# One decoder layer on eight cores: a value projection moved ahead of the queries, a rotation on one engine, a head norm in two passes

## The chip, the cores and the metric

The kernel runs on the 8 cores of one Trainium2 chip. Each core makes 128 of the 1024 token rows of the output, and the cores exchange nothing. The metric is device time in microseconds, that of the slowest core. A core has TensorE (PE, matmuls and transposes into PSUM, eight banks of 512 columns), VectorE (DVE), ScalarE (ACT), GpSimd (POOL), and SyncE (SP), which here issues every DMA.

## The reference, cut to what matters

A decoder layer in fp32: two token mixers from one projection of x (stick-breaking attention and retention with rotated keys and queries), merged by gates, then memory cross-attention and a SwiGLU feed-forward, each followed by a layer norm.

```python
h = x @ w_in[l]
sb_q, sb_k, sb_v = ...        # 8 heads x 64
r_q = rotary(...); r_k = rotary(...)      # 4 heads x 128
r_v, r_g = ...                # 4 heads x 256
# stick-breaking, per head, s < t:
z = q @ k.T / 8
w[t, s] = sigmoid(z[t, s]) * prod_{s<j<t} (1 - sigmoid(z[t, j]))
y_sb = (w @ sb_v) @ w_sb_o
# retention: o_n = sum_{m<=n} gamma_h^(n-m) (q_n . k_m) v_m
ret = head_norm(retention(r_q, r_k, r_v))
y_ret = (silu(r_g) * ret) @ w_ret_o
mix = (gate0 * y_sb + gate1 * y_ret) @ w_mix_o
```

## The kernel before

Every product is made in three matmuls from numbers that are split into a high and a low part (`triple`: high x high, high x low, low x high). Weights stream in as chunks of 128 x 1024 (512 KB) in the order of the list `ITEMS`. For each chunk SP loads the raw numbers, ACT copies the high part (L916, a ring of six, `w_hi`), and DVE subtracts it for the low part (L1105, `lo_first`, `lo_gates` and others). A raw slot is used again when PE has consumed its chunk, nine to twelve chunks later. All engines have an order written out by hand, and wait for each other on counting semaphores.

The stages on PE, in order: the retention keys of all 8 token tiles in two passes of four tiles (banks 0 to 3, then 4 to 7); the projections of the queries of both mixers (`queries`, banks 0 and 1) and of the retention gate (`ret_g`, banks 2 and 3), 8 chunks each; three groups of transposes; eight rounds that weigh tokens by rotated keys (`kd_hi`, `kd_lo`), make the gates and the retention's state and values; the keys of the first stick-breaking pair; the retention's output (`ret`); the stick-breaking values of all tiles (`sb_v`, 192 matmuls, all eight banks); and then a loop over four head pairs.

Rotation of keys, before: for each tile DVE scales the keys by their decay from PSUM into SBUF (`copy_keys`, L1129), multiplies by the cosines (L1143), POOL multiplies by the sines in two halves (L470), and DVE joins them in two halves (L1148, L1149). The rotated keys are then split: high part on ACT (L925), low part on DVE (L1136).

Pair loop, round p. PE makes logits of pair p (12 matmuls, L481 with `sk`, `sbq`), then the keys of pair p + 1 (`stick_keys`, 48 matmuls in two halves), within whose second half it transposes the weights of both heads of pair p (L524 with `beta`), and then the weighted values (16 matmuls, `stick_values`, L481 with `wT`, `v_parts`). DVE and ACT work between logits and weights: DVE adds the mask (L1282), ACT makes two sigmoids of each head (L1008, L1014), DVE scans a product along the keys (L1286) and multiplies (L1289); the second head's second sigmoid waits for the first head's product. DVE and ACT then split the new keys (L977, L1238) and the transposed weights (L921, L1119), split one chunk, and sum the heads' outputs (L1025, L1305, L1307, L1027, L1310). In the last round the projection `ret_o` stands in place of the keys. The head norm of `ret` (L1252 to L1266 on DVE, with a square root on ACT, L993) is made ahead of the loop, while PE makes `sb_v`.

Of the kernel before, what the change touches and what calls it, by code (L numbers as in the profile page):

```python
# [17 lines left out]
ALU = mybir.AluOpType  # L18
# [6 lines left out]
P = 128  # L25
# [49 lines left out]
ITEMS += [("sb_k", 0)] + [("sb_v", k) for k in range(KT // 2)] + [("sb_k", p) for p in range(1, SB_PAIRS)]  # L75
# [113 lines left out]
def layer_program(nc, windowT, tokens, own, stream, rows, rope_k, rope_q, decay, consts, out):  # L189
    ctx = ExitStack()  # L190
    with ctx:
# [34 lines left out]
        with ExitStack() as st:  # L226
            x_hi, x_lo = pair(st, "x", [P, KT, SEQ])

            with ExitStack() as s2:
                kd_hi, kd_lo = pair(s2, "kd", [P, TILES - 1, HALF])  # L230
                with ExitStack() as s3:
                    rk = sb(s3, "rk", [P, TILES, RET_HEADS, 2, ROT])
                    rope_a = sb(s3, "rope_a", [P, RET_HEADS, 2, ROT])
                    rope_b = sb(s3, "rope_b", [P, RET_HEADS, 2, ROT])
                    cs_k = sb(s3, "cs_k", [P, 2, TILES, ROT])
                    rq_t = sb(s3, "rq_t", [P, 2, RET_HEADS, ROT])
                with ExitStack() as s3:
                    g_hi, g_lo = pair(s3, "g", [P, 2, HALF])
                    state_hi, state_lo = pair(s3, "state", [P, D])
                    rv_hi, rv_lo = pair(s3, "rv", [P, D])  # L240

                sb(s2, "past_rope", [P, TILES * HALF + 2 * HALF + 2 * TILES * ROT + 2 * RET_HEADS * ROT])
                cs_q = sb(s2, "cs_q", [P, 2, RET_HEADS, ROT])
                key_decay = sb(s2, "key_decay", [P, TILES, RET_HEADS])
                sbq = sb(s2, "sbq", [P, HALF])
                rq = sb(s2, "rq", [P, RET_HEADS, 2, ROT])
                rkT_hi, rkT_lo = pair(s2, "rkT", [P, HALF])
                rqT_hi, rqT_lo = pair(s2, "rqT", [P, HALF])
                s_hi, s_lo = pair(s2, "s", [P, HALF])

            with ExitStack() as s2:
                v_parts = sb(s2, "v_parts", [P, TILES, SB_HEADS, 2, SB_DIM], F32R)
                beta = sb(s2, "beta", [P, 2, SEQ])
                with ExitStack() as s3:

                    sb(s3, "past_rv", [P, 2 * (TILES - 1) * HALF + 4 * HALF + 4 * D - 2 * TILES * HALF - 2 * SEQ])
                    ret = sb(s3, "ret", [P, RET_HEADS, RET_V])
                wT = sb(s2, "wT", [P, 2, TILES, 2, P], F32R)
                sk_hi, sk_lo = pair(s2, "sk", [P, SEQ])
                stick = sb(s2, "stick", [P, SEQ + 1])  # L260
# [28 lines left out]
        rk_ready, rk_copied, rope_b_done, rk_roped = (sem(n) for n in ("rk_ready", "rk_copied", "rope_b_done", "rk_roped"))  # L289
# [107 lines left out]
        VALUES = (4, 5, 6, 7, 0, 1, 2, 3)  # L397

# [63 lines left out]

        @block.gpsimd
        def _(pool):
            def sines(t):
                pool.wait_ge(rk_copied, t + 1)
                if t:
                    pool.wait_ge(rk_roped, t)
                for a in range(2):
                    x = pool.tensor_tensor(rope_b[:, :, a, :], rk[:, t, :, 1 - a, :],  # L470
                                           cs_k[:, 1, t, None, :].to_broadcast([P, RET_HEADS, ROT]), ALU.mult)
                x.then_inc(rope_b_done, 1)

            pool.wait_ge(consts_loaded, 16 * 6)
            for t in range(TILES):
                sines(t)

        @block.tensor
        def _(pe):
# [95 lines left out]
            pe.wait_ge(rk_copied, TILES)  # L575
            pe.wait_ge(rq_roped, 1)
            turn("ret_q", 0, rq[:].rearrange("p h a r -> p (h a r)"))
            pe.wait_ge(rk_roped, TILES)
            turn("ret_k", 0, rk[:, TILES - 1, :, :, :].rearrange("p h a r -> p (h a r)"))
# [58 lines left out]
            def turn_weights(p):  # L638
                for hd in range(2):
                    pe.wait_ge(w_ready, 2 * p + hd + 1)  # L640
                    for hf in range(2):
                        turn("w", 4 * p + 2 * hd + hf, beta[:, hd, half(hf)])
                if p == SB_PAIRS - 2:
# [31 lines left out]
            def wait_value_bank(b):  # L675
                if b in (0, 1):

                    pe.wait_ge(sk_lo_done, b + 1)
                elif b in (2, 3):

                    pe.wait_ge(ret_copied, b - 1)

            for k in range(KT):
                cols = half(k % 2)
                wh = chunk_hi("sb_v", k // 2)[:, cols]
                wl = chunk_lo("sb_v", k // 2)[:, cols]
                for n, t in enumerate(VALUES):
                    if k == 0:
                        wait_value_bank(t)
                    x = triple(ps[:, t, :], x_hi[:, k, tile(t)], x_lo[:, k, tile(t)], wh, wl, k == 0, k == KT - 1)  # L690
                    if k == KT - 1 and n < TILES - 1:
                        x.then_inc(v_ready, 1)
# [842 lines left out]
```

## Time and profile before

| | before |
|---|---|
| median of 3 runs | 522.82 us (522.16, 522.82, 533.51) |
| the profiled execution's own time | 521.71 us |
| span of its slowest core (core 2) | 519.9 us |
| spans of the eight cores | 517.4 to 519.9 us |
| PE busy | 489.5 us, 94% |
| DVE busy | 370.3 us, 71% |
| ACT busy | 278.3 us, 54% |
| POOL busy | 18.8 us, 4% |

Times in the rows are us from the start of the core's span; the profile is that of core 2. A matmul's end is modelled and overlaps the next one's start, so the distance between starts tells how fast PE goes. The granted clock of PE is given as a share of 2.4 GHz; 0.5 is 1.2 GHz.

### The profile page before, as it was taken

To read this page: it belongs to the slowest core of one execution; us is meant where nothing else is said; L and a number is where in the kernel's file an instruction comes from. 1 tells how busy PE (TensorE), PEld (TensorE's weight loads), DVE (VectorE), ACT (ScalarE), POOL (GpSimd) and SP (SyncE) were. 2 spreads that over 40 slices of the span, in tenths; PEclk is the share of its full clock that TensorE was granted. 3 is DMA by queue.
4 is the path that set the end of the run, shared out by engine and by line. 5 is a ranking of instruction groups with operands and counts; after the bars stand their busy time and mean duration, and the time that the engine had idled before them with its cause. 6 is when DMAs were issued, how large, how long until landed. Compare 5 with 4: busy or idle time off the path is not lost.

```text
span 519.9 us, 6166 instructions; the slowest of 8 cores (517.4 to 519.9 us)
## 1 busy us (share of the span) xinstructions
PE 489.5 (94%) x2357; PEld 398.4 (77%) x2357; DVE 370.3 (71%) x436; ACT 278.3 (54%) x352; POOL 18.8 (4%) x20
## 2 busy tenths in 40 slices
PE   6999897999999999999988969999998999999994
PEld 4887655888888888887877759898887778888883
DVE  3657999547545644027787798989738798898886
ACT  4552655435365451026445666657636577777672
POOL 0005350000000000000000000000000000000000
PEclk8999998999999999999999989999999999999999
DMA  7997781079296611111110678999998999999701
GB/s 220 302 333 236 235 231 56 1 269 331 102 340 215 239 40 43 40 42 40 42 40 1 210 234 260 298 342 321 323 334 305 259 343 333 334 316 333 266 2 40
DMA packets 30413, 107.31 MB, mean 206 GB/s; under 512 B 3504, under 2 KB 3888, under 8 KB 30384
## 3 DMA queue, kind: packets, MB, share of 16 engines
q1 hardware_dynamic: 30384, 106.92, 63.1%
q8 instruction: 19, 0.31, 0.3%
q14 instruction: 10, 0.08, 0.1%
HBM read 106.38 MB, written 0.52 MB: 206 GB/s over the span
## 4 chain that ended last, share of the span: by engine, by line
PE 72%; DVE 18%; DMA 4%; ACT 3%; issue 2%; POOL 1%; SPq 0%; DVEq 0%; POOLq 0%; ACTq 0%
PE ps L481 69%; DVE lo_first L1105 4%; DMA raw_first<-windowT 4%; DVE stick L1286 4%; PE ps L524 2%; DVE beta L1289 2%; ACT stick L1014 1%; DVE rope_a L1143 1%; DVE rk L1129 1%; DVE lo_gates L1105 1%; POOL rope_b L470 1%; ACT beta L1008 1%; DVE rk L1149 1%; DVE stats L1345 1%; DVE kd_lo L1136 0%
## 5 line engine op out<-in xcount | busy, mean ns | idle before, releaser
L1105 DVE TENSOR_TENSOR lo_first<-raw_first,w_hi 128x1024 fp32r<-128x1024 f32 (+1 forms) x111 | 133.1, 1235 | 28.9 <-ACT w_hi L916 28.3
L916 ACT ACTIVATE w_hi<-raw_first 128x1024 fp32r<-128x1024 f32 (+1 forms) x111 | 111.9, 1047 | 30.7 <-DMA raw_first<-stream 18.0
L481 PE MATMUL ps<-w_hi,x_hi 128*128 128x512 f32 x208 | 71.5, 402 | 2.7 <-ACT x_hi L916 2.7
L481 PE MATMUL ps<-lo_first,x_hi 128*128 128x512 f32 x192 | 67.3, 405 | 4.8 <-DVE lo_first L1105 4.8
L481 PE MATMUL ps<-w_hi,x_lo 128*128 128x512 f32 x208 | 71.5, 402 | 0.0
L481 PEld LDWEIGHTS ps<-w_hi,x_hi 128*128 128x128 f32 x208 | 39.5, 190 | 12.4 <-ACT x_hi L916 3.5
L481 PEld LDWEIGHTS ps<-lo_first,x_hi 128*128 128x128 f32 x192 | 35.9, 191 | 16.3 <-DVE lo_first L1105 8.6
L481 PEld LDWEIGHTS ps<-w_hi,x_lo 128*128 128x128 f32 x208 | 40.1, 193 | 9.8
L481 PE MATMUL ps<-w_hi,tb_hi 128*128 128x512 f32 x120 | 46.1, 406 | 1.1 <-DVE lo_first L1105 1.1
L481 PE MATMUL ps<-w_hi,tb_lo 128*128 128x512 f32 x120 | 45.2, 399 | 0.0
L1105 DVE TENSOR_TENSOR lo_mem<-raw_mem,w_hi 128x1024 fp32r<-128x1024 f32 x24 | 28.0, 1220 | 1.0 <-ACT w_hi L916 1.0
L481 PEld LDWEIGHTS ps<-w_hi,tb_hi 128*128 128x128 f32 x120 | 22.7, 190 | 7.2 <-issue 2.0
L481 PEld LDWEIGHTS ps<-w_hi,tb_lo 128*128 128x128 f32 x120 | 23.1, 193 | 5.7
L1286 DVE TENSOR_TENSOR_SCAN stick<-stick 128x1024 f32<-128x1024 f32 x8 | 18.3, 2291 | 10.5 <-ACT stick L1014 10.5
L481 PE MATMUL ps<-x_hi,w_hi 128*128 128x512 f32 x64 | 25.6, 400 | 0.0
L481 PE MATMUL ps<-x_hi,lo_first 128*128 128x512 f32 x64 | 25.2, 393 | 0.0
L481 PE MATMUL ps<-x_lo,w_hi 128*128 128x512 f32 x64 | 25.0, 391 | 0.0
L1275 DVE TENSOR_TENSOR v_parts<-ps,v_parts 128x256 fp32r<-128x256 f32 x16 | 5.6, 420 | 27.0 <-ACT v_parts L1002 27.0
L916 ACT ACTIVATE w_hi<-raw_mem 128x1024 fp32r<-128x1024 f32 x24 | 23.9, 1050 | 1.1 <-PE ps L481 1.1
L1105 DVE TENSOR_TENSOR lo_gates<-raw_gates,w_hi 128x1024 fp32r<-128x1024 f32 x19 | 23.2, 1248 | 1.3 <-ACT w_hi L916 1.1
L481 PE MATMUL ps<-lo_first,tb_hi 128*128 128x512 f32 x48 | 17.9, 415 | 4.7 <-DVE lo_first L1105 4.7
L481 PE MATMUL ps<-kd_hi,w_hi 128*128 128x512 f32 x56 | 22.1, 395 | 0.0
(244 smaller groups left out, 971.9 us busy)
## 6 DMA issues: line engine op xcount, KB each, us to landing
raw_first<-stream SPq DMA_DIRECT2D x103, 512.0 KB, 9.2
raw_mem<-stream SPq DMA_DIRECT2D x24, 512.0 KB, 16.2
raw_gates<-stream SPq DMA_DIRECT2D x17, 512.0 KB, 17.6
raw_heads<-stream SPq DMA_DIRECT2D x16, 512.0 KB, 18.5
raw_window<-stream SPq DMA_DIRECT2D x15, 512.0 KB, 15.1
raw_first<-tokens SPq DMA_DIRECT2D x6, 512.0 KB, 9.5
raw_first<-windowT SPq DMA_DIRECT2D x5, 512.0 KB, 14.0
ln_gain<-rows SPq DMA_DIRECT2D x3, 512.0 KB, 15.8
```

Source lines behind the costliest of these rows:

```text
L470: x = pool.tensor_tensor(rope_b[:, :, a, :], rk[:, t, :, 1 - a, :], cs_k[:, 1, t, None, :].to_broadcast([P, RET_HEADS, ROT]), ALU.mult)
L481: return pe.matmul(out, l, r, start=start, stop=stop, skip_group_check=True)
L524: x = pe.transpose(bank[:, tile(j)], src[:, tile(j)], ident[:])
L916: act.activation(parts(i)[0], raw_as_parts(i), ACT.Copy).then_inc(hi_done, 1)
L1008: act.activation(beta[:, hd, :], z, ACT.Sigmoid)
L1014: act.activation(stick[:, 0:SEQ], z, ACT.Sigmoid, scale=-1.0).then_inc(z_read, 1)
L1105: dve.tensor_tensor(lo, raw_as_parts(i), f32(hi), ALU.subtract).then_inc(lo_done, 1)
L1129: dve.tensor_tensor(rk[:, t, :, :, :].rearrange("p h a r -> p h (a r)"), ps[:, t, :].rearrange("p (h r) -> p h r", r=RET_QK), key_decay[:, ...
L1143: step(dve.tensor_tensor(rope_a[:].rearrange("p h a r -> p (h a) r"), rk[:, t, :, :, :].rearrange("p h a r -> p (h a) r"), cs_k[:, 0, t, N ...
L1275: x = dve.tensor_tensor(value_part(t, 1)[b], v[:, :, b, :], f32(value_part(t, 0)[b]), ALU.subtract)
L1286: dve.tensor_tensor_scan(left[:, ::-1], left[:, ::-1], left[:, ::-1], 1.0, ALU.mult, ALU.bypass).then_inc(stick_scanned, 1)
L1289: dve.tensor_tensor(beta[:, hd, :], beta[:, hd, :], stick[:, 1:SEQ + 1], ALU.mult).then_inc(w_ready, 1)
```

## The change

It does four things.

1. The `sb_v` projection moves from behind the retention's output to between the retention keys and the queries, in the weight stream and in every engine's order. It goes tile by tile: tiles 0 to 3 one after the other, each as soon as the keys in its bank are rotated, then tiles 4 to 7 together for six of eight steps and one by one for the last two. The splits of its results (`values_high` on ACT, `values_low` on DVE) and of the keys stand in the same stretch.
2. POOL rotates no more. DVE alone rotates a tile, with four operations of 512 columns: decay from PSUM into PSUM, cosines and sines from PSUM, and a sum in SBUF. A third table (minus sine) is loaded, so the table grows from 128x1024 to 128x1536. Rotated keys go through three buffers in place of eight, and SBUF is laid out anew.
3. The head norm is made in two passes inside the pair loop: the moments in round 0, the square root on ACT at the end of round 0, the rest in round 1.
4. In the loop, the transposes of the two heads stand apart, at the fourth and the seventh step of the keys' second half. Low and high parts of two `ret_o` chunks move ahead within the last two rounds.

```diff
+ITEMS += [("sb_v", k) for k in range(KT // 2)]
 ITEMS += [(name, k) for name in ("queries", "ret_g") for k in range(KT)] + [("tokens", 0)]
...
-ITEMS += [("sb_k", 0)] + [("sb_v", k) for k in range(KT // 2)] + [("sb_k", p) for p in range(1, SB_PAIRS)]
+ITEMS += [("sb_k", p) for p in range(SB_PAIRS)]
...
+            def value_tiles(tiles, ks):
+                for k in ks:
+                    wh, wl = (w[:, half(k % 2)] for w in (chunk_hi("sb_v", k // 2), chunk_lo("sb_v", k // 2)))
+                    for t in tiles:
+                        if k == 0:
+                            pe.wait_ge(rk_roped, t + 1 if t < 4 else TILES)
+                        x = triple(ps[:, t, :], x_hi[:, k, tile(t)], x_lo[:, k, tile(t)], wh, wl, k == 0, k == KT - 1)
...
+            for t in range(4):
+                value_tiles([t], range(KT))
+            value_tiles(range(4, TILES), range(KT - 2))
+            for t in range(4, TILES):
+                value_tiles([t], range(KT - 2, KT))
+            pe.wait_ge(v_lo_done, 2)
             project("queries", range(KT), 0, own_hi, own_lo)
...
-                        if p and hf and k == KT // 2:
-                            turn_weights(p - 1)
+                        if p and hf and k in (KT // 2, KT - 1):
+                            turn_weights(p - 1, k // (KT - 1))
...
+            def rotate_keys(t):
+                keys = ps[:, t, :].rearrange("p (h r) -> p h r", r=RET_QK)
+                step(dve.tensor_tensor(keys, keys, key_decay[...], ALU.mult))
+                own_results()
+                dve.tensor_tensor(rk[:, t % 3, ...], ps[:, t, :]..., cs_k[:, 0, t, ...], ALU.mult)
+                step(dve.tensor_tensor(rope_b[:], ps[:, t, :]...[:, :, ::-1, :], cs_k[:, 1:3, t, :]..., ALU.mult))
+                own_results()
+                dve.tensor_tensor(turned_keys, turned_keys, rope_b[:]..., ALU.add).then_inc(rk_roped, 1)
...
+                if p == 0:
+                    act.wait_ge(ret_var, 1)
+                    act.wait_ge(edges_ready, 1)
+                    act.activation(std[:], moments[:, :, 1], ACT.Sqrt, bias=eps[:]).then_inc(ret_std, 1)
...
                     if p == SB_PAIRS - 1 and hd == 0:
-                        lo_to(AT["ret_o", 6])
+                        lo_to(AT["memt", 0])
...
+                if p == 0:
+                    retained_moments()
+                if p == 1:
+                    retained_gated()
                 if p == SB_PAIRS - 2:
-                    lo_to(AT["ret_o", 4])
+                    lo_to(AT["ret_o", 6])
```

DVE during the second pass of the keys, before: the scaled copies (`rk<-ps`) of tiles 0 to 3, then the first rotations. A row is the line, the operation and what is written from what.

```order
L1105 TENSOR_TENSOR x_lo<-raw_first,x_hi 128x2x512
L1129 TENSOR_TENSOR rk<-ps,key_decay 128x512 x4
L1143 TENSOR_TENSOR rope_a<-rk,cs_k 128x512
L1148 TENSOR_TENSOR rk<-rope_a,rope_b 128x4x64
L1149 TENSOR_TENSOR rk<-rope_a,rope_b 128x4x64
```

The same place in the change, the first tile of keys:

```order
L1114 TENSOR_TENSOR ps<-ps,key_decay 128x512
L1116 TENSOR_TENSOR rk<-ps,cs_k 128x512
L1119 TENSOR_TENSOR rope_b<-ps,cs_k 128x512
L1123 TENSOR_TENSOR rk<-rk,rope_b 128x512
L1089 TENSOR_TENSOR x_lo<-raw_first,x_hi 128x2x512
L1089 TENSOR_TENSOR lo_first<-raw_first,w_hi 128x1024
L1128 TENSOR_TENSOR kd_lo<-rk,kd_hi 128x512
```

The four rotations of a pass no longer follow the four copies in a block: each tile is rotated whole, and the low parts of two chunks (a window and a key chunk here, `sb_v` chunks behind tiles 2 and 3) and a key split stand between one rotation and the next.

ACT at the end of round 0 of the pair loop, before: the head outputs' copies and their high part, and then the first sigmoid of round 1 (`beta<-ps`).

```order
L977 ACTIVATE sk_hi<-ps 128x512
L1025 ACTIVATE sb_part<-ps 64x128 x2
L1027 ACTIVATE sbT_hi<-sb_out 128x128
L1008 ACTIVATE beta<-ps 128x1024
L1014 ACTIVATE stick<-ps 128x1024
```

In the change:

```order
L970 ACTIVATE sk_hi<-ps 128x512
L1005 ACTIVATE sb_part<-ps 64x128 x2
L1007 ACTIVATE sbT_hi<-sb_out 128x128
L1011 ACT_TABLE_LOAD
L1011 ACTIVATE std<-moments,eps 128x4
L988 ACT_TABLE_LOAD
L988 ACTIVATE beta<-ps 128x1024
```

Two table loads and the square root stand between the heads' outputs of round 0 and the first sigmoid of round 1.

DVE at the end of round 0, before: the second half of the low keys, the sums of the two heads, their low part, the next mask (`ps<-ps,neg`).

```order
L1238 TENSOR_TENSOR sk_lo<-ps,sk_hi 128x512
L1305 TENSOR_TENSOR sb_out<-ps,sb_part 64x128
L1307 TENSOR_TENSOR sb_out<-ps,sb_out 64x128
...
L1310 TENSOR_TENSOR sbT_lo<-sb_out,sbT_hi 128x128
L1282 TENSOR_TENSOR ps<-ps,neg 128x128 x2
```

In the change, the end of round 0 with the moments, and then, from `rstd` on, the rows that stand in the same place at the end of round 1:

```order
L1217 TENSOR_TENSOR sk_lo<-ps,sk_hi 128x512
L1232 BN_STATS stats<-ret 128x6 x4
L1236 BN_AGGR moments<-stats 128x2 x4
L1285 TENSOR_TENSOR sb_out<-ps,sb_part 64x128
...
L1241 RECIPROCAL rstd<-std 128x4
L1244 TENSOR_SCALAR ret<-ret,moments,rstd 128x256 x4
L1248 TENSOR_TENSOR gated<-gated,ret 128x1024
```

The norm's rows stand between the low keys and the sums in both rounds, ahead of the next round's mask.

## Rows read from the trace of the kernel before

**Rows 1.** The page, part 1: PE's busy time, share, instructions.

```profile
PE 489.5 (94%) x2357; PEld 398.4 (77%) x2357; DVE 370.3 (71%) x436; ACT 278.3 (54%) x352; POOL 18.8 (4%) x20
```

**Rows 2.** Waits of PE: who waited for whom, us in total, times, longest.

```profile
PE ps L481 <- DVE lo_first L1105: 10.6, 7, 2.7
```

**Rows 3.** Timeline of PE, 50 to 92 us: start, length, instruction, idle before.

```profile
50.81 1.20 PE L481 MATMUL ps<-lo_first,x_hi 128*128 128x512 f32 x4 [0.49 <-DVE lo_first L1105]
...
55.58 0.63 PE L481 MATMUL ps<-w_hi,x_hi 128*128 128x512 f32 x2
...
91.30 0.48 PE L481 MATMUL ps<-kd_hi,w_hi 128*128 128x512 f32 x1
```

**Rows 4.** Stretches: length; busy of PE, PEld, DVE, ACT, POOL; clock; DMA.

```profile
303.00:305.70 2.70, 0.06 (x1) 0.06 (x1) 2.67 (x4) 2.44 (x3) 0.00 (x0) 1.00 0.98 316
306.30:309.70 3.40, 3.40 (x10) 2.57 (x9) 3.40 (x4) 0.00 (x0) 0.00 (x0) 0.55 0.26 72
190.27:235.15 44.88, 44.88 (x194) 35.91 (x192) 13.31 (x31) 10.64 (x21) 0.00 (x0) 1.00 0.11 37
```

**Rows 5.** Lines L1143 and L1211: ns minimum/median/maximum, first and last start.

```profile
L1143 DVE TENSOR_TENSOR rope_a<-rk,cs_k x8: 678/684/1225, 40.1 to 76.4; 128x512 f32<-128x512 f32 x8
...
L1211 DVE TENSOR_TENSOR ps<-ps,causal x1: 700/700/700, 97.7 to 97.7; 128x512 f32<-128x512 f32 x1
```

**Rows 6.** Timeline of ACT near 38 us: the first query chunk's high part.

```profile
38.58 1.06 ACT L916 ACTIVATE w_hi<-raw_first 128x1024 fp32r<-128x1024 f32 x1 [0.18 <-DMA raw_first<-stream]
```

**Rows 7.** Timeline of DVE, one round; last, the page's row of the scans.

```profile
254.88 0.50 DVE L1282 TENSOR_TENSOR ps<-ps,neg 128x128 f32<-128x128 f32 x2
...
264.16 1.23 DVE L1289 TENSOR_TENSOR beta<-beta,stick 128x1024 f32<-128x1024 f32 x1
...
268.29 1.22 DVE L1105 TENSOR_TENSOR lo_first<-raw_first,w_hi 128x1024 fp32r<-128x1024 f32 x1
269.97 0.69 DVE L1238 TENSOR_TENSOR sk_lo<-ps,sk_hi 128x512 fp32r<-128x512 f32 x1 [0.46 <-ACT sk_hi L977]
...
272.86 0.50 DVE L1282 TENSOR_TENSOR ps<-ps,neg 128x128 f32<-128x128 f32 x2
...
L1286 DVE TENSOR_TENSOR_SCAN stick<-stick 128x1024 f32<-128x1024 f32 x8 | 18.3, 2291 | 10.5 <-ACT stick L1014 10.5
```

**Rows 8.** Timeline of PE, the same round: logits, second head's transposes, next logits.

```profile
253.16 0.50 PE L481 MATMUL ps<-sk_hi,sbq_hi 64*128 64x512 f32 x2
...
265.44 1.09 PE L524 MATMUL ps<-ident,beta 128*128 128x128 f32 x8 [1.31 <-DVE beta L1289]
...
271.13 0.50 PE L481 MATMUL ps<-sk_hi,sbq_hi 64*128 64x512 f32 x2
```

**Rows 9.** The head norm: two stretches (columns as rows 4), then ACT's timeline.

```profile
191.10:192.92 1.82, 1.82 (x10) 1.46 (x9) 1.78 (x8) 1.27 (x1) 0.00 (x0) 1.00 0.00 0
193.28:196.14 2.86, 2.86 (x14) 2.29 (x13) 2.79 (x7) 2.82 (x3) 0.00 (x0) 1.00 0.03 9
...
192.95 0.30 ACT L993 ACTIVATE std<-moments,eps 128x4 f32<-128x4 f32 x1 [0.58 <-DVE moments L1256]
...
235.94 1.28 ACT L1008 ACT_TABLE_LOAD   x1
237.24 1.02 ACT L1008 ACTIVATE beta<-ps 128x1024 f32<-128x1024 f32 x1
```

**Rows 10.** Last round: PE's logits of pair 3, DVE's last turned low parts.

```profile
289.98 0.50 PE L481 MATMUL ps<-sk_hi,sbq_hi 64*128 64x512 f32 x2
...
311.18 2.48 DVE L1119 TENSOR_TENSOR wT<-ps,wT 128x512 fp32r<-128x512 f32 x4
```

**Rows 11.** Core 5: its span and clock, then its PE timeline.

```profile
core 5: 518.7 us, clock 0.994
...
56.29 0.63 PE L481 MATMUL ps<-w_hi,x_hi 128*128 128x512 f32 x2
...
90.16 0.48 PE L481 MATMUL ps<-kd_hi,w_hi 128*128 128x512 f32 x1
```

More of the change, by code:

```diff
@@ L243, in layer_program @@
[L243 to L257, printed above, removed]
@@ L635, in _, with turn_weights @@
                 weigh_values(k)
[L638 to L643, printed above, removed]
+            def turn_weights(p, hd):
+                pe.wait_ge(w_ready, 2 * p + hd + 1)
+                for hf in range(2):
+                    turn("w", 4 * p + 2 * hd + hf, beta[:, hd, half(hf)])
+                if p == SB_PAIRS - 2 and hd:
                     pe.wait_ge(ret_gated, 1)
@@ L672, in _ @@
                     x.then_inc(ret_ready, 1)
[L675 to L692, printed above, removed]
-                if k % 2:
-                    x.then_inc(ring_used, 1)
             def logits(p):
                 pe.wait_ge(sk_lo_done, 2 * p + 2)
-                if p == 0:
-                    pe.wait_ge(v_lo_done, 4)
-                else:
+                if p:
                     wait_turn("w", 4 * p - 1)
@@ L924, in keys_split_high, with values_high @@
                 act.wait_ge(rk_roped, t + 1)
[L925 removed]
+                act.activation(kd_hi[:, t, :], rk[:, t % 3, :, :, :].rearrange("p h a r -> p (h a r)"), ACT.Copy
                                ).then_inc(kd_hi_done, 1)
[L928 to L932 removed]
+            def values_high(t):
+                if t < TILES - 1:
+                    act.wait_ge(v_ready, t + 1)
+                else:
+                    after_chunk(act, "sb_v", KT // 2 - 1)
+                v = ps[:, t, :].rearrange("p (q b d) -> p q b d", b=2, d=SB_DIM)
+                for b in range(2):
+                    x = act.activation(value_part(t, 0)[b], v[:, :, b, :], ACT.Copy)
+                x.then_inc(v_hi_done, 1)
+            hi_to(AT["window1", 3])
+            keys_split_high(0)
+            hi_to(AT["sb_v", 0])
+            keys_split_high(1)
+            hi_to(AT["sb_v", 2])
+            keys_split_high(2)
+            hi_to(AT["queries", 0])
+            keys_split_high(3)
+            for t in range(4, TILES):
+                if t < TILES - 1:
+                    keys_split_high(t)
+                values_high(t - 4)
+            hi_to(AT["queries", 5])
+            for t in range(4, TILES):
+                values_high(t)
             hi_to(lead("queries", KT - 1))
             after_chunk(act, "queries", KT - 1)
+            act.wait_ge(rk_roped, TILES)
             act.activation(sbq[:], ps[:, 0, :], ACT.Copy, scale=SB_DIM ** -0.5).then_inc(sbq_copied, 1)
[L936 to L938 removed]
             hi_to(lead("ret_g", KT - 1))
@@ L990, in _ @@
                                ).then_inc(ret_copied, 1)
-            act.wait_ge(ret_var, 1)
-            act.wait_ge(edges_ready, 1)
-            act.activation(std[:], moments[:, :, 1], ACT.Sqrt, bias=eps[:]).then_inc(ret_std, 1)
-            hi_to(lead("sb_v", KT // 2 - 1))
-            for n, t in enumerate(VALUES):
-                if n < TILES - 1:
-                    act.wait_ge(v_ready, n + 1)
-                else:
-                    after_chunk(act, "sb_v", KT // 2 - 1)
-                v = ps[:, t, :].rearrange("p (q b d) -> p q b d", b=2, d=SB_DIM)
-                for b in range(2):
-                    x = act.activation(value_part(t, 0)[b], v[:, :, b, :], ACT.Copy)
-                x.then_inc(v_hi_done, 1)
             for p in range(SB_PAIRS):
@@ L1277, in _, with retained_moments, retained_gated @@
-            dve.wait_ge(edges_ready, 2)
+            def retained_moments():
+                dve.wait_ge(ret_copied, 2)
+                for h in range(RET_HEADS):
+                    x = dve.bn_stats(stats[:, h, :], ret[:, h, :])
+                step(x)
+                own_results()
+                for h in range(RET_HEADS):
+                    x = dve.bn_aggr(moments[:, h, :], stats[:, h, :])
+                x.then_inc(ret_var, 1)
+            def retained_gated():
+                dve.wait_ge(ret_std, 1)
+                step(dve.reciprocal(rstd[:], std[:]))
+                own_results()
+                for h in range(RET_HEADS):
+                    x = dve.tensor_scalar(ret[:, h, :], ret[:, h, :], moments[:, h, 0:1], rstd[:, h:h + 1], ALU.subtract, ALU.mult)
+                step(x)
+                own_results()
+                dve.wait_ge(g_silu, 2)
+                dve.tensor_tensor(gated[:], gated[:], ret[:].rearrange("p h v -> p (h v)"), ALU.mult).then_inc(ret_gated, 1)
```

158 lines of the change are left out of this document (60 added, 98 removed).

## The prediction

> **What bounds the kernel now.** I read four views, in this order. First the busy shares on the page: TensorE (PE) is busy for 94% of the span [rows 1], so the time is TensorE's work plus the moments at which it stands still. Second, PE's waits: the largest group is weight chunks whose low part VectorE (DVE) had not yet made [rows 2]. Third, the timeline, to see where those waits lie. The second key pass ends and the queries begin at 55.58, and the first state product stands at 91.30 [rows 3]: 35.72 us. What is worked there is 16 chunks of 6 matmuls and 12 transposes. A matmul of 512 columns starts every 0.234 us in the undisturbed sb_v stretch (44.88 us for 192 [rows 4]) and a transpose takes about 0.11 (8 in 0.9, [rows 8]), so the work is 22.5 + 1.3 = 23.8 us. **11.9 us of that stretch are loss.** DVE makes low parts there and rotates keys at once, and shares the rotation with GpSimd (POOL): the same 512-column product takes 0.68 us, and up to 1.23 where it meets POOL [rows 5]. A second stall of 0.49 stands at 50.81 [rows 3].
>
> Fourth, the loop over the four head pairs. One round takes 17.97 us, from the logits of pair 1 at 253.16 to those of pair 2 at 271.13, and PE waits in it 1.31 us for the weights of the second head [rows 8]. The reader should see that this round is a ring through two engines, with little slack beside the 1.31: logits, mask on DVE, two sigmoids, scan and product on DVE, then the same for the second head (mask at 254.88, last product done at 264.16 + 1.23 = 265.39, so 10.51 us), then transposes, low parts, the low keys (done at 270.66), the two sums, and the next mask at 272.86 [rows 7]. Whatever is put on DVE between the low keys and the mask lengthens this ring. The head norm lies outside it now, under the sb_v stretch, where PE never stops.
>
> **The change part by part** (times on the profiled core, core 2).
>
> *sb_v moved.* The same 192 matmuls, 44.9 us [rows 4], leave 190.27 to 235.15 and start where the queries did. Zero in itself, if it is fed. Its four chunks take the places of the first four query chunks in the load order; the first of these landed just before 38.58 [rows 6], and the larger cosine table puts it about 0.8 us later (256 KB more, at the pace of the rows). A tile is 24 matmuls, 5.6 us; tile 0 needs the fourth chunk's low part some 4.5 us after its start. By the new order DVE does, from 34 us on, four times: a rotation (four 512-column operations), two low parts of 1.2, one key split of 0.7. A rotation costs 4 x 0.68, or 0.70 from PSUM to PSUM [rows 5]: about 2.75 with its waits. Together 5.9 each, so the fourth chunk is ready near 56 and wanted near 59. The stall at 50.81 goes as well, since that low part now stands ahead of the second rotation. The other four rotations are covered by the value tiles; each waits behind the values of one tile (PE end + 1.75 us, then 2.75), so the last is done 4.5 us after tile 2 and wanted 5.6 us after it: 1.1 us to spare. If a rotation were free, nothing more would come of it; if it cost half as much again (1.4 more, POOL's effect), PE would wait 0.3 to 3 us.
>
> *Queries and retention gate.* DVE enters this stretch with no keys left to rotate; ScalarE (ACT) has five query chunks split and DVE too. DVE needs 1.2 us a chunk against PE's 1.4. The rotation of the queries (2.5 us) falls into a lead of four chunks. So I count the stretch at its work: **-11.9 - 0.5 = -12.4 us on core 2.** But the slowest core sets the time. Core 5 ends at 518.7 and its stretch is 56.29 to 90.16, 33.87 us [rows 11], so it gains 10.1 and would end at 508.6, where core 2 would end at 507.5. **Gain of the slowest core: 519.9 - 508.6 = 11.3.** Bounds: nothing, if another wait takes the place, and 12.4.
>
> *The pair loop*, from logits to logits, with the rows' own steps:
> - Pair 0 to 1. The second head's transposes now stand nine matmuls (2.1 us) later than the first head's. PE reaches them 0.6 us after the product is done, so the wait of 1.31 is gone there. But only three matmuls now follow them, and the low keys don't come sooner: from the transposes, two turned halves on ACT, a chunk's high part, its low part (268.29) and the low keys (269.97) [rows 7] make 4.75 us, where PE's own work is 3.6. So 12.25 + 0.6 + 4.75 = 17.6 (18.0 before). The split of the turns brings 0.4, not 1.3.
> - Pair 1 to 2. The moments stand on DVE between low keys and sums: 1.82 us [rows 9]. On ACT the square root now stands between two sigmoids: a table load of 1.28 before it, the root at 0.30, and a load after it, 1.30 to the next activation [rows 9]: 2.88 us behind the transposed sum. DVE's last split and mask run beside it, so I take 2.2 (bounds 0 and 2.88). The mask normally comes 1.9 us after the logits' start; 1.9 + 1.8 + 2.2 + 10.5 = 16.4, then the 4.8: 21.2 (17.97 before), **+3.2**.
> - Pair 2 to 3. The gated part, 2.86 us [rows 9], stands in the same place: 1.9 + 2.9 + 10.5 = 15.25. Then the transposes, with those of the retained heads behind them; their low parts end 4.2 later, and 16 value matmuls take 2.0: 21.5. Before, 271.13 to 289.98 [rows 8, 10], 18.85: **+2.65**.
> - Pair 3 to the last value matmuls. Before, from 289.98 to the end of the last turned low part (311.18 + 2.48 = 313.66 [rows 10]): 23.7 us, DVE full. The change moves low parts of ret_o within this stretch (2 earlier) and none out of it. One waits for its high part behind ACT's last sigmoid (about 1.0): 25.0, **+1.3**.
>
> Sum of the loop: -0.4 + 3.2 + 2.65 + 1.3 = **+6.8 us**.
>
> *Clock.* Before, PE stands still from 303.0 to 305.7, and the stretch from 306.3 to 309.7, ten matmuls, shows a granted clock of 0.55 [rows 4], close to the lower level of 1.2 GHz; there it cost nothing, as DVE was late anyway. Now ret_o is done sooner and PE stands some 4 us just before the last value matmuls, whose stretch is PE's alone. A matmul at the lower level loses about 0.2; some eight: **+1.7** (bounds 0 and twice that).
>
> *A page that speaks against the square root's place.* The rows price a table switch at 1.28 to 1.30 from the load to the next activation [rows 9]. The Trainium skill, "ScalarE: Activation LUTs", section "What ACT_TABLE_LOAD costs", puts a switch at about 2.66 us, since it adds a drain of about 1.38 to the load, and says to batch by table set. By it the two switches would take 2.8 us more and the sum would end at 522.4. By that page's rule the trace agrees on the load and leaves no room for the drain. The sum goes by the rows.
>
> **Sum.** 521.71 (the profiled execution) - 11.3 + 6.8 + 1.7 = 518.9. That execution lies 0.45 and 1.1 us below two of the three shown (522.16, 522.82); I add 0.7. **519.6 us**, 0.6% under the median of 522.82.
>
> **Rivals.**
> - *The loop takes the additions in.* DVE idles 10.5 us before the eight scans [rows 7], 2.6 a round, while it waits for sigmoids; if the head norm fell there, the loop would not grow and the clock would not fall: 519.6 - 6.8 - 1.7 = 511.1, and with PE's waits at the transposes fully gone 508.2. Against it: DVE works in order, and the new rows stand ahead of the mask. Chance 0.12.
> - *The early stalls stay in part.* Query chunks might come late again, or the rotations might eat the 1.1 us. Half of 11.3 left gives 525.2. For: the first use of PSUM-to-PSUM rotation has only one like row [rows 5]. Against: 45 us with four chunks to load. Chance 0.08.
> - *A table switch costs a drain too.* If ACT stood still after each of the two loads for as long again as a load takes (1.28 [rows 9]), the first sigmoid of pair 1, which starts the ring, would come 2.6 us later: 522.2. Against: 1.30 from the load to the next activation [rows 9]. Chance 0.12. The Trainium skill's page cited above is the one that speaks for it.
> - *The clock falls in the loop (slower).* PE now waits in four pieces of 1 to 2 us per round. If that were enough to grant 1.2 GHz through rounds 1 and 2, their 16.4 us of PE work each become about 33, past the 21.3 of the ring: 519.6 + 2 x 11.5 = 542.6. It decides once about 27 us run at the lower level. Against: stalls as short as 1.31 are followed by the full clock in all of today's rounds (0.234 a matmul). Chance 0.04.
>
> **Numbers.** My forecast 0.64. With the table rival (0.12) and the partial one (0.08) this is 0.84 between 513 and 525.5, which is the range; left out are the two far ones. About 2% (10.5 us) is what a measurement of this kernel tells from no change. Faster by more: the first rival, 0.12. Slower by more: the clock, 0.04. Within: 0.84.
>
> **What would show it.** No PE gap over 0.5 us between 45 and 123 us, the first state product near 123.5. Logits of pair 0 near 222.5 and then 17.6, 21.2 and 21.5 us between logits. PE waits at both turns of pairs 1 and 2. A stretch of half clock after the last pair's turns. I am wrong if the rounds stay at 18 us, if sb_v's stretch takes more than 46 us, or if the queries stretch again holds stalls of 2 us.

## The result and the profile after

The changed kernel takes 515.95 us in the median, the kernel before 523.01 in the same comparison: the ratio is 0.9868, with a 95% interval of 0.9846 to 0.989. By that ratio it is 6.9 us (1.3%) faster, and within 2%. The forecast was 519.6. The profiled execution, core 7 its slowest, took 515.62 us, 6.1 less than the profiled one before. In part of the executions several cores were granted a lower clock, in nearly all of e5 to e12 (0.81 from some 300 us on): of those kernels earlier stretches or cores at full clock are used and, but for one of e10, no times, and the times of e1 and e2 are means of their two executions without it.

The page, part 1 (as [rows 1]):

```profile
PE 484.4 (94%) x2357; PEld 397.8 (77%) x2357; DVE 371.1 (72%) x436; ACT 277.0 (54%) x352; POOL 0.2 (0%) x4
```

Waits of PE (as [rows 2]: who waited for whom, us in total, times, longest):

```profile
PE ps L507 <- DVE beta L1265: 6.2, 5, 1.5
PE ps L464 <- DVE wT L1103: 4.1, 1, 4.1
PE ps L464 <- DVE lo_first L1089: 2.8, 3, 1.2
...
PE ps L464 <- DVE sk_lo L1217: 1.9, 2, 1.0
```

The low parts of weight chunks (`lo_first`) cost PE 2.8 us in place of 10.6: 1.6 of it in the last pair, and 1.1 near 411 us, a wait that stood before at 417 too. The wait for the weights of the head pairs, ahead of their transposes (`beta`) and behind them (`wT`), is now the large one. A transpose is called a turn below.

Timeline of PE, core 7 (as [rows 3, 8, 10]): the last matmul on the window but for sb_v, the first state product, the logits of the pairs (sk_hi), both turns of pairs 1 to 3 (ident), the last value matmuls, the memory's first keys.

```profile
53.99 0.39 PE L464 MATMUL ps<-w_hi,x_lo 128*128 128x512 f32 x1
...
122.65 0.48 PE L464 MATMUL ps<-kd_hi,w_hi 128*128 128x512 f32 x1
...
221.37 0.50 PE L464 MATMUL ps<-sk_hi,sbq_hi 64*128 64x512 f32 x2
...
238.85 0.50 PE L464 MATMUL ps<-sk_hi,sbq_hi 64*128 64x512 f32 x2 [0.93 <-DVE sk_lo L1217]
...
250.51 1.09 PE L507 MATMUL ps<-ident,beta 128*128 128x128 f32 x8 [1.53 <-DVE beta L1265]
...
255.16 1.09 PE L507 MATMUL ps<-ident,beta 128*128 128x128 f32 x8 [1.48 <-DVE beta L1265]
...
259.88 0.50 PE L464 MATMUL ps<-sk_hi,sbq_hi 64*128 64x512 f32 x2 [0.99 <-DVE sk_lo L1217]
...
270.36 1.09 PE L507 MATMUL ps<-ident,beta 128*128 128x128 f32 x8 [0.37 <-DVE beta L1265]
...
275.00 1.09 PE L507 MATMUL ps<-ident,beta 128*128 128x128 f32 x8 [1.46 <-DVE beta L1265]
...
281.31 0.50 PE L464 MATMUL ps<-sk_hi,sbq_hi 64*128 64x512 f32 x2
...
298.77 1.09 PE L507 MATMUL ps<-ident,beta 128*128 128x128 f32 x8 [1.39 <-DVE beta L1265]
304.00 3.75 PE L464 MATMUL ps<-wT,v_parts 128*128 128x256 f32 x16 [4.14 <-DVE wT L1103]
307.55 0.41 PE L464 MATMUL ps<-memT_hi,w_hi 128*128 128x256 f32 x1
```

Between 12 and 221 us this core's PE shows no wait above 0.15 us. The rounds, read from logits to logits, are 17.48, 21.03 and 21.43 us.

Timeline of DVE, core 7, round of pair 1 (as [rows 7, 9]): low keys, moments, the first scan; then the gated part and the first scan of pair 2.

```profile
238.12 0.68 DVE L1217 TENSOR_TENSOR sk_lo<-ps,sk_hi 128x512 fp32r<-128x512 f32 x1
238.72 1.39 DVE L1232 BATCH_NORM_STATS2 stats<-ret 128x6 f32<-128x256 f32 x4
240.15 0.38 DVE L1236 BATCH_NORM_AGGREGATE moments<-stats 128x2 f32<-128x6 f32 x4
...
242.37 0.50 DVE L1254 TENSOR_TENSOR ps<-ps,neg 128x128 f32<-128x128 f32 x2
246.91 2.29 DVE L1262 TENSOR_TENSOR_SCAN stick<-stick 128x1024 f32<-128x1024 f32 x1 [4.04 <-ACT stick L994]
...
259.74 0.16 DVE L1241 RECIPROCAL rstd<-std 128x4 f32<-128x4 f32 x1
259.94 1.38 DVE L1244 TENSOR_SCALAR ret<-ret,moments,rstd 128x256 f32<-128x256 f32 x4
261.36 1.22 DVE L1248 TENSOR_TENSOR gated<-gated,ret 128x1024 f32<-128x1024 f32 x1
...
266.75 2.29 DVE L1262 TENSOR_TENSOR_SCAN stick<-stick 128x1024 f32<-128x1024 f32 x1 [1.81 <-ACT stick L994]
```

Timeline of ACT, core 7, the same round:

```profile
242.03 1.28 ACT L1011 ACT_TABLE_LOAD   x1
243.32 0.30 ACT L1011 ACTIVATE std<-moments,eps 128x4 f32<-128x4 f32 x1
243.64 1.28 ACT L988 ACT_TABLE_LOAD   x1
244.93 1.03 ACT L988 ACTIVATE beta<-ps 128x1024 f32<-128x1024 f32 x1
```

DVE waits 4.04 us for pair 1's first scan and 1.81 for pair 2's: the two loads and the root are the difference of 2.23.

Stretches of core 7 behind the last pair's turns (columns as [rows 4]):

```profile
302.10:308.90 6.80, 4.90 (x23) 4.93 (x24) 4.70 (x10) 0.70 (x3) 0.00 (x0) 0.50 0.56 222
304.00:307.55 3.55, 3.55 (x16) 3.55 (x17) 2.21 (x5) 0.27 (x1) 0.00 (x0) 0.50 0.69 279
```

Every core shows such a stretch of granted clock 0.50, 1.2 GHz, from 300 to 302 us on; before, the one at 306.3 [rows 4] was followed by a wait for DVE that took it up.

The sum by its terms, us, slowest core to slowest core:

| term | forecast | measured |
|---|---|---|
| to the logits of pair 0 | -11.3 | -13.8 (235.15 to 221.37) |
| round 0 to 1 | -0.4 | -0.5 (18.01 to 17.48) |
| round 1 to 2 | +3.2 | +3.1 (17.97 to 21.03) |
| round 2 to 3 | +2.65 | +2.6 (18.85 to 21.43) |
| logits of pair 3 to the last value matmuls | +1.3 | +0.7 (22.03 to 22.69) |
| half clock behind | +1.7 | +1.9 (value matmuls 2.28 to 3.55, then 0.6 up to the next turn) |
| sum | -2.8 | -6.1 |

### The profile page after: what moved, and what is told of

It is laid out like the page before. It is cut to its first block, busy times and chain, and to the rows that moved or that the text cites. A ratio compares the mean times of both kernels' runs of the same rounds, so it can differ in the third digit from the quotient of the medians.

```text
span 513.8 us, 6163 instructions; the slowest of 8 cores (511.5 to 513.8 us)
## 1 busy us (share of the span) xinstructions
PE 484.4 (94%) x2357; PEld 397.8 (77%) x2357; DVE 371.1 (72%) x436; ACT 277.0 (54%) x352; POOL 0.2 (0%) x4
## 4 chain that ended last, share of the span: by engine, by line
PE 84%; DVE 10%; ACT 3%; issue 1%; DMA 1%; SPq 0%; ACTq 0%
PE ps L464 81%; DVE stick L1262 3%; PE ps L507 2%; DVE beta L1265 1%; DMA raw_first<-windowT 1%; DVE lo_first L1089 1%; ACT stick L994 1%; DVE wT L1103 1%; DVE stats L1325 1%; ACT beta L988 0%; ACT w_hi L891 0%; DVE memT_lo L1089 0%; DVE sk_lo L1217 0%; DVE x L1338 0%; DVE mq L1338 0%
## 5 line engine op out<-in xcount | busy, mean ns | idle before, releaser
L1089 DVE TENSOR_TENSOR lo_first<-raw_first,w_hi 128x1024 fp32r<-128x1024 f32 (+1 forms) x111 | 130.1, 1211 | 28.4 <-ACT w_hi L891 27.8
L464 PE MATMUL ps<-lo_first,x_hi 128*128 128x512 f32 x174 | 59.4, 401 | 0.0
L464 PEld LDWEIGHTS ps<-w_hi,x_hi 128*128 128x128 f32 x208 | 39.0, 188 | 11.9 <-ACT x_hi L891 2.8
L464 PEld LDWEIGHTS ps<-lo_first,x_hi 128*128 128x128 f32 x174 | 33.2, 191 | 7.7
L948 ACT ACTIVATE g_hi<-ps 128x512 fp32r<-128x512 f32 x8 | 4.8, 598 | 38.3 <-PE ps L464 38.3
L1193 DVE TENSOR_TENSOR g_lo<-ps,g_hi 128x512 fp32r<-128x512 f32 x8 | 5.5, 691 | 27.2 <-ACT g_hi L948 27.2
L464 PE MATMUL ps<-x_hi,lo_first 128*128 128x512 f32 x64 | 25.2, 394 | 0.0
```

What stands on the lines that cost most here:

```text
L464: return pe.matmul(out, l, r, start=start, stop=stop, skip_group_check=True)
L948: act.activation(g_hi[:, k % 2, :], ps[:, k % 2, :], ACT.Copy).then_inc(g_hi_done, 1)
L1089: dve.tensor_tensor(lo, raw_as_parts(i), f32(hi), ALU.subtract).then_inc(lo_done, 1)
L1193: dve.tensor_tensor(g_lo[:, k % 2, :], ps[:, k % 2, :], f32(g_hi[:, k % 2, :]), ALU.subtract).then_inc(g_lo_done, 1)
```

## The experiments

Theory: the loop is a ring through DVE and ACT (each round waits for the one before it), in which a row costs by its place; the move of sb_v, not the rotation, frees the early stretch; why the changed kernel starts sooner was open.

Rounds and last pair (columns: logits of pair 0 to 1, 1 to 2, 2 to 3, then to the last value matmuls), one core each, us; the ratio is to the kernel before in the same comparison:

| kernel | 0-1 | 1-2 | 2-3 | last | time, ratio |
|---|---|---|---|---|---|
| before | 18.01 | 17.97 | 18.85 | 22.03 | 523.01 |
| after | 17.48 | 21.03 | 21.43 | 22.69 | 515.95, 0.9868 |
| e1 norm left out | 17.47 | 17.47 | 18.82 | 22.71 | 510.4, 0.9772 [0.9748, 0.9796] |
| e2 no root | 17.48 | 18.79 | 21.43 | 22.70 | 513.8 |
| e3 turns joined, core 4 | 18.02 | 22.88 | 21.28 | 23.00 | 521.5, 0.9972 [0.9959, 0.9985] |
| e3, core 5 | 18.01 | 23.78 | 24.10 | 23.01 | |
| e4 before with the split | 17.50 | 17.49 | 18.80 | 21.73 | 521.25, 0.9979 [0.9969, 0.999] |
| e7 turned low parts first | 17.47 | 21.02 | 21.45 | 18.32 | |
| e15 norm in the waits | 17.48 | 17.49 | 18.80 | 22.72 | 508.75, 0.9735 [0.9708, 0.9762] |
| e14 both | 17.48 | 17.49 | 18.82 | 18.33 | 508.18, 0.9716 [0.9689, 0.9743] |

**e1_norm_out**

```diff
-                if p == 0:
-                    retained_moments()
-                if p == 1:
-                    retained_gated()
```

Beyond these lines the square root on ACT goes too, and PE waits for the gate alone where it waited for the product.

> The changed kernel without the head norm of the retained output (moments, square root, scaling and the product with the gate are left out, so this part of the computation is missing). Theory (the ring through DVE and ACT): the moments (1.82 us) and the root (2.2) leave the round of pair 1, the gated part (2.86) that of pair 2; the rounds go from 21.0 and 21.4 us to 17.5 and 18.6, the first stays at 17.5, and the time falls by 6.3 us, from 515.95 to about 509.6. Rival (TensorE is the limit as soon as a part of the norm is gone, or the last stretch gives it back): less than 4 us saved, over 512.

Both rounds shrink as expected, by 3.56 and 2.61 us. The time falls by 5.5; from the logits of pair 0 to the end the cores gain 6.3 in the mean (292.5 to 286.2), the rest lies in their starts. So the norm is the whole addition of these two rounds; the 0.7 of the last pair stays.

**e2_root_copied**

```diff
-  act.activation(std[:], moments[:, :, 1], ACT.Sqrt, bias=eps[:])
+  act.activation(std[:], moments[:, :, 1], ACT.Copy)
```

> The changed kernel with a copy in place of the square root, so that no table is loaded inside the pair loop (the root itself is left out). Theory: DVE's wait ahead of the first scan of pair 1 goes from 4.04 to about 1.8 us, as in the other pairs, and the time falls by 2.2 us, to about 513.7; the two table loads of 1.28 then explain nearly all of it. Rival (a switch costs a drain as well, about 2.66 us each, as the Trainium skill's page on the activation tables says): 4 us or more saved, below 512. Rival (the loads lie beside the sums and the mask): less than 0.7 us saved.

Timeline of DVE, core 7, first scan of pair 1:

```profile
241.98 2.29 DVE L1262 TENSOR_TENSOR_SCAN stick<-stick 128x1024 f32<-128x1024 f32 x1 [1.81 <-ACT stick L994]
```

The wait is 1.81 in place of 4.04, the round 2.24 us shorter, the time 513.1 and 514.5 us, in the mean 2.1 less than the changed kernel. The theory holds; the moments' own price is the rest, 18.79 - 17.48 = 1.3. The two loads and the root take 2.90 us of ACT, from 242.03 to 244.93, and the round feels 2.24 of them. The Trainium skill, "ScalarE: Activation LUTs", section "What ACT_TABLE_LOAD costs", puts about 2.66 us on a switch, a load and a drain; two would take 5.3, an estimate from that figure. The trace agrees on the load (1.28) and leaves no room for the drain, with 1.29 from either load to the next activation.

**e3_turns_joined**

```diff
-  if p and hf and k in (KT // 2, KT - 1):
-      turn_weights(p - 1, k // (KT - 1))
+  if p and hf and k == KT // 2:
+      turn_weights(p - 1, 0)
+      turn_weights(p - 1, 1)
```

> The changed kernel with both heads' transposes again in one place, ahead of the last twelve matmuls of the keys. Theory: the chain from the transposes to the low keys decides, 4.75 us with the split and about 5.1 without, so each of the three rounds grows by 0.3 to 0.4 us and the time by about 1.1, to 517. Rival (the split removed the whole wait of 1.31 us in each round): 3.9 us longer, 519.9.

Neither theory held in time: 5.6 us longer. The first round grew by 0.5, close to what the chain says (0.3 to 0.4). Timeline of PE, core 5, the turn of pair 1's second head:

```profile
254.20 1.97 PE L507 MATMUL ps<-ident,beta 128*128 128x128 f32 x8 [3.55 <-DVE beta L1266]
```

Stretches of core 5 (clock the third value from the end):

```profile
252.10:258.90 6.80, 4.70 (x15) 4.07 (x16) 6.31 (x8) 2.14 (x3) 0.00 (x0) 0.50 0.00 0
276.00:282.80 6.80, 6.00 (x22) 5.46 (x23) 6.02 (x9) 3.33 (x5) 0.00 (x0) 0.50 0.00 0
```

With the norm in the ring the joined turns make one wait of 3.55 us in each of the next two rounds. The granted clock falls to 0.50 around it on all eight cores in the round of pair 1, and on all but core 4 in the round of pair 2. There core 4, with the same wait, kept the clock and took 21.28 us, no longer than with the split (21.43); core 5 lost it and took 24.10. So in that round joining costs the clock alone, 2.8 us; in the round of pair 1 no core kept it, and its share there is not separated. The split keeps the wait in two pieces (1.53 and 1.48), behind which the clock stays full. This is the rival "the clock falls in the loop" in small; the split of the turns stood against it.

**e4_before_split**: the kernel before with `turn_weights(p, hd)` in the two places.

> The kernel before with only the split of the two heads' transposes. Theory: rounds of 17.6, 17.6 and 18.5 us in place of 18.0, 18.0 and 18.85, 1.1 us less in all, about 521.8. Rival (the whole wait goes): 3.9 us less, 519. It also shows a second start of a kernel that still has sb_v late: the first matmul on the window came at 8.4 us in the mean of the eight cores before and at 6.6 after. If that is scatter of the first loads, the mean here lies anywhere from 6.5 to 8.5; if the change itself starts sooner, it lies at 8 or above.

1.1 us by the ratio, as expected. The first matmul on the window stands at 8.6 us in the mean, which speaks for the change having an earlier start. Means of the eight cores, us; in the last row the range of the ten other profiles with sb_v early:

| kernel | second load lands | 73rd window matmul | last (192nd) | first state product | logits of pair 0 |
|---|---|---|---|---|---|
| before | 7.69 | 27.14 | 55.21 | 89.98 | 233.57 |
| e4 split | 7.87 | 27.78 | 55.69 | 90.05 | 233.75 |
| e5 DVE rotates alone | 7.06 | 26.08 | 53.87 | 88.42 | 231.95 |
| e10 table padded | 5.75 | 24.87 | 53.75 | 89.09 | 232.90 |
| after | 5.89 | 25.41 | 53.16 | 121.82 | 220.45 |
| e9 GpSimd shares | 6.06 | 25.00 | 52.75 | 123.53 | 222.14 |
| e13 table split | 7.56 | 26.57 | 54.31 | 122.92 | 221.55 |
| ten others | 5.4-6.1 | 24.3-25.6 | 52.0-53.3 | 120.6-121.9 | 219.2-220.5 |

**e5_rotation_alone**: in the kernel before, GpSimd's block goes and DVE makes its two products in `rotate_keys`.

> The kernel before with only GpSimd's two products of each rotation given to DVE, nothing moved. Theory (it is the move of sb_v that frees the queries' stretch; who rotates matters less): the first state product stays near 91 us, since DVE gains about 0.7 us a tile of work and loses the meetings with GpSimd; 522 to 526 us. Rival (the meetings with GpSimd were the cause of the early stalls): the first state product comes 5 us sooner or more, and the time is 518 or less. The start: in the two kernels with sb_v late the 73rd matmul on the window stood at 27.1 and 27.8 us in the mean of the cores, in the four with sb_v early at 24.8 to 25.6. If that belongs to GpSimd's program, this kernel shows about 25.2; if to the placement in memory, 27 or more.

From the last window matmul to the first state product it takes 34.55 us, before 34.77: giving the rotation to DVE alone (here in six operations, in the change in four) does nothing there. The changed kernel takes 121.82 - 53.16 - 44.88 (sb_v) = 23.78. So the move does it. The 73rd window matmul, at 26.08, lies between the two values expected (25.2 and 27) and does not decide on the start.

**e9_pool_shared**: in the changed kernel DVE writes decayed keys to SBUF, GpSimd makes the sines' products, DVE waits for them.

> The changed kernel with the rotation shared again: DVE decays the keys into SBUF, GpSimd makes the two products with the sines (3.26 us a tile in the kernel before), DVE waits for them. Theory: a rotation takes about 5 us in place of 2.75; the prediction put 1.1 us of slack on the last four and 3 us on the fourth sb_v chunk, so TensorE waits some 3 to 6 us between 45 and 85 us, and the time is 519 to 522. Rival (the move of sb_v alone is enough, the sharing hides): under 1 us longer than the changed kernel.

Timeline of PE, core 0, first value tile behind the last rotation:

```profile
77.54 0.47 PE L479 MATMUL ps<-w_hi,x_hi 128*128 128x512 f32 x1 [1.62 <-DVE rk L1138]
```

From the last window matmul to the first state product it takes 70.78 us, the changed kernel 68.66: 2.1 more, most of it this wait (0.5 to 1.8 us on the eight cores); the slack of 1.1 us is used up. The first four rotations hid on five cores; cores 2, 4 and 6 wait 0.5 to 1.1 us at 55 to 56. Both expectations missed in size. Of the 11.0 us by which the change shortens this part, some 2.1 thus hang on DVE rotating alone once sb_v has moved, the rest on the move.

**e6_norm_in_waits, e15** (in short; the old places are empty)

```diff
+  # DVE, behind the masks of the pair, ahead of its first scan
+  if p == 0: retained_moments()
+  if p == 1: retained_scaled()
+  if p == 2: gated = gated * ret
+  # ACT, pair 0, behind the third sigmoid
+  act.activation(std[:], moments[:, :, 1], ACT.Sqrt, bias=eps[:])
+  act.activation(neg_max[:, 0:1], eps[:], ACT.Sigmoid)
```

> The changed kernel with the head norm in the waits of the loop: moments behind the masks of pair 0, scaling behind those of pair 1, the product with the gate behind those of pair 2 (DVE waits 1.81 us there for the sigmoids), and the root between the third sigmoid of pair 0 and the fourth, where ACT waits 2.70 us. Theory: what counts is the place of the rows in the ring, not their number; rounds of about 17.8, 17.5 and 18.9 us, 5.7 us less than the changed kernel, about 510.3. Rival (DVE or ACT are full, so the rows cost the same wherever they stand): 514 or more.

> The kernel of e6_norm_in_waits once more, for its time on such a chip: about 510 us, as the kernel without the norm.

Timeline of DVE (e15, core 0), masks and first scan of pair 1:

```profile
240.21 0.50 DVE L1253 TENSOR_TENSOR ps<-ps,neg 128x128 f32<-128x128 f32 x2
240.62 0.17 DVE L1242 RECIPROCAL rstd<-std 128x4 f32<-128x4 f32 x1
240.82 1.38 DVE L1245 TENSOR_SCALAR ret<-ret,moments,rstd 128x256 f32<-128x256 f32 x4
242.59 2.29 DVE L1267 TENSOR_TENSOR_SCAN stick<-stick 128x1024 f32<-128x1024 f32 x1 [0.38 <-ACT stick L999]
```

Timeline of ACT (e15, core 0), pair 0:

```profile
224.78 1.04 ACT L988 ACTIVATE beta<-ps 128x1024 f32<-128x1024 f32 x1
225.82 1.28 ACT L992 ACT_TABLE_LOAD   x1
227.12 0.30 ACT L992 ACTIVATE std<-moments,eps 128x4 f32<-128x4 f32 x1
227.43 1.28 ACT L993 ACT_TABLE_LOAD   x1
228.72 0.20 ACT L993 ACTIVATE neg_max<-eps 128x1 f32<-128x1 f32 x1
```

The same rows, behind the masks in place of ahead of the sums, and the root between two sigmoids where ACT waited, cost nothing: the rounds are those without any norm, and the time is 508.75 us. e12, the same kernel, had the same rounds.

**e7_turned_first**

```diff
-                    lo_to(AT["sb_o", 0])
-                    weights_low(p)
+                    weights_low(p)
+                    lo_to(AT["sb_o", 0])
```

> The changed kernel with one exchange on DVE behind the last scan: the low parts of the last turned weights ahead of the four low parts of the memory's chunks. Theory: TensorE's wait of 4.14 us ahead of the last value matmuls falls under 1.5 us and the half clock behind it goes (1.9 us on each core); a wait of 2.5 to 3 us for the memory's chunks takes its place, so the time falls by 2.7 us from the wait and up to 1.9 from the clock, to between 511.4 and 513.2. Rival (DVE is full there and only the order of two waits changes, half clock included): less than 1 us.

Timeline of PE, core 2:

```profile
298.77 2.56 PE L464 MATMUL ps<-wT,v_parts 128*128 128x256 f32 x16
304.08 0.55 PE L464 MATMUL ps<-memT_hi,w_hi 128*128 128x256 f32 x1 [2.75 <-DVE lo_window L1089]
```

The wait ahead of the value matmuls is gone and one of 2.75 stands behind them, as expected; but the clock of 0.50 stays (on cores 2, 3, 6 and 7, used here) and now falls on the memory's keys. From the logits of pair 0 to the end these four take 290.7 to 292.3 us, the changed kernel 292.4: 0.1 to 1.7 less, near the rival.

**e8_both, e14**: both edits, and `("memt", 1)` behind `("mem_k", 0)` in the load order.

> Both of the foregoing, and the second half of the transposed memory one place later in the load order, so that the memory's first keys need two low parts in place of three. Theory: the gains add, 5.7 and 3 to 5 us, and 1.2 for the third chunk: 505 to 507 us. Rival (TensorE's own work bounds the rounds and the stretch behind them): over 508.

> The kernel of e8_both once more, for its time on a chip whose cores keep their clock: 506 us, 0.967 of the kernel before, since its undisturbed cores took 502.3 to 504.9 us in two profiles.

508.18 us: the fastest version, but only 0.6 us under e15 and 2 above what was expected. From the logits of pair 0 to the end, where the cores' starts do not count, it takes 284.1 us on every core and e15 285.4 to 286.7, so the end gives some 1.9 of the 4 to 6 us expected of it. PE waits 1.62 us for the memory's first chunk, and 0.6, 0.2 and 0.4 in the 17 us behind it; DVE is busy for 45.2 of the 49 us from 288 to 337 (core 0). The gain of the loop adds, that of the end mostly does not. The half clock is gone on seven cores of eight. e11, the same kernel, had the same rounds.

**e10_table_padded**: in the kernel before, `rope_k` in DRAM has a third part that is not loaded.

> The kernel before with the cosine table in DRAM as large as the changed kernel's (768 KB, of which the same 512 KB are loaded). The second load of the program landed at 7.7, 7.9 and 7.1 us in the mean of the cores in the three kernels with sb_v late and at 5.5 to 6.1 in the seven with sb_v early, and the 73rd matmul stands about 2 us sooner there. If the size of this tensor in DRAM (the place of what lies behind it) decides, the second load lands near 5.8 us here and the time falls by about 2 us; if not, it lands at 7 or later and the time is that of the kernel before.

The second load lands at 5.75 and the 73rd matmul comes 2.3 us sooner, but the logits of pair 0 only 0.7: the rest of the key passes and the queries' stretch take 0.8 and 0.6 us longer. The one time that can be used, 522.32 us, shows nothing of the 2 us expected.

**e13_table_split**

```diff
-  sp.dma_start(cs_k[:]..., rope_k)
+  sp.dma_start(cs_k[:, 0:2, :, :]..., rope_k)
+  sp.dma_start(cs_k[:, 2, :, :]..., rope_n)
```

> The changed kernel with its larger table as two tensors in DRAM: the first as large as in the kernel before (512 KB), the third part (256 KB) in a tensor of its own behind all others, one load more. Theory (the size of the first tensor decides where the first loads' data lie): the second load lands at 7 to 8 us again in the mean of the cores, the 73rd matmul stands at 27 us, and here nothing behind it takes that up: the logits of pair 0 come about 2 us later in the mean (222.4 against 220.5), and the time is about 518. Rival (the start belongs to something else of the changed kernel): second load at 5.5 to 6.1, 73rd matmul at 25, 516.

Timeline of ACT, core 0 of e13, then core 0 of the changed kernel: the first window part's high part, which waits for that load.

```profile
8.66 0.63 ACT L892 ACTIVATE x_hi<-raw_first 128x512 fp32r<-128x512 f32 x1 [1.96 <-DMA raw_first<-windowT]
```

```profile
5.97 0.63 ACT L891 ACTIVATE x_hi<-raw_first 128x512 fp32r<-128x512 f32 x1 [0.66 <-DMA raw_first<-windowT]
```

The late start is back (7.56), and the logits come 1.1 us later than after the change (about 2 expected), outside the range of the ten others. The time is 517.68, a ratio of 0.9895 [0.9872, 0.9917]: some 1.4 us of the change's 6.9 come with the size of a DRAM tensor, though the intervals of the two ratios overlap.

## Why the prediction was off

The sign and the order of the terms were right; the size was not: the sum is 3.3 us short in the profiled execution.

The step that failed is "Gain of the slowest core: 519.9 - 508.6 = 11.3"; it measured 13.8. Its inner step was right: the queries' stretch was counted at its work, 23.8 us, and takes 23.78 in the mean of the cores. What it put at nothing is the start. It took each core's start from the execution before, and costed the larger table only as a later landing of the chunks behind it, 0.8 us; the table's size brought the first loads 1.8 us earlier instead (7.69 to 5.89, means). In the kernel before, most of such a gain is lost again in the stretches behind it (e10: 2.3 became 0.7); with the early stretch free of stalls more of it stays (e13: 1.1 at the logits, some 1.4 in time). Core 5, on which the term rested, started its first window matmul at 5.46 in place of 9.17 and gained 15.0 us up to the logits, 10.1 of it in the queries' stretch as forecast. But one core's start is partly chance: in the kernels with sb_v early core 5 starts anywhere from 5.46 to 8.28, and the slowest cores themselves, 2 before and 7 after, start only 0.6 us apart. The rest of the 2.5 us is the slowest core's distance from the mean, 1.6 us before and 0.9 after.

Part of that distance arises in the queries' stretch (36.0 us on core 2, 34.8 in the mean), and there the prediction overlooked something. It put the 11.9 us of core 2 down to DVE alone; but core 2 was granted half the clock twice in that stretch, behind PE waits of 2.13 and 2.53 us. Stretches of core 2, before (columns as [rows 4]):

```profile
63.60:67.00 3.40, 3.40 (x9) 2.08 (x7) 3.37 (x5) 1.68 (x2) 1.91 (x2) 0.50 0.92 282
87.50:90.90 3.40, 3.40 (x13) 2.86 (x12) 3.40 (x4) 1.41 (x3) 0.00 (x0) 0.50 0.00 0
```

Five of the eight cores show such a piece. On the three without (1, 5 and 6) it takes 34.0 to 34.1 us from the last window matmul to the first state product. After the change no core is below full clock between 13 and 300 us. What the clock alone cost is not separated, as the waits behind a slow piece get shorter.

A smaller miss of the same kind: the last pair's stretch, "25.0, +1.3", measured +0.7. DVE waited 0.90 us for the high part of ret_o's last chunk, behind the last sigmoid, where about 1.0 was said; with it the 23.7 make 24.7, so 0.3 of the 25.0 had no row behind it from the start. The 0.7 us added for the median was also too much: the profiled execution after lies within 0.4 of its median.

Point by point. *sb_v moved*: right, no PE gap above 0.5 us between 45 and 123 us; the first state product stood at 122.65 on core 7 (123.5 forecast). *Slack of 1.1 us on the last rotations*: right in kind (sharing the rotation turned it into a wait of 1.62 on core 0, e9). *The split*: 0.5 a round (0.4 said), not 1.3 (e4). What was not seen is its worth inside the changed loop, 5.6 us (e3). *Moments and root*: 3.1 of 3.2, the root 2.24 of 2.2 (e2), but the moments 1.3 of 1.8; that the sum came out is partly luck, as the round without the norm's rows (17.48 in e1) was counted at 1.9 + 10.5 + 4.8 = 17.2. *Gated part*: 2.6 of 2.65. *Half clock*: 1.9 of 1.7, in the place named. *Rivals*: the loop did not take the additions in where they were put, but would have behind the masks (e15); no drain showed; the early stalls did not stay; the clock fell in the loop only with the split undone (e3).

## What to carry to other kernels

In a ring through two engines the price of a row is set by where it stands: the same norm cost 6.2 us ahead of the sums and sigmoids of the next round, and nothing behind the masks, where DVE waits for the sigmoids. A split that seems to bring little may be what keeps a long wait in pieces, behind which the clock stayed full here, so undo it inside the new kernel before judging it. When a stretch stops being bound by stalls, small differences of the program's start, which it used to absorb, reach the end; compare the starts of both kernels in the mean of all cores, since one core's start scatters by some 3 us, before booking a gain to the edit.

## What the chip showed that was not expected

The size of one tensor in DRAM, loaded as the 13th load or left partly unread, moves the landing of the second load by 1.7 to 1.9 us in the mean of eight cores (7.69 to 5.75 in e10, 5.89 to 7.56 in e13). Kernels with 512 KB show 7.1 to 7.9 in four profiles, those with 768 KB 5.4 to 6.1 in thirteen. What in the placement does it was not tried. The table load itself, 1.28 us, could be hidden whole: a sigmoid of one column (0.20 us) behind the root brings the table back within ACT's wait (e15). Nor did the clock follow the length of a wait alone: with the same 3.55 us core 4 kept it in one round and lost it in another (e3).
